# Two small groups at the ends of the prologue's modulation, an earlier norm of the latents, and a last product over four rows at once

## The diff under test

The modulation of the prologue goes in five groups of 2, 4, 4, 4 and 2 column blocks. A small group needs 8 loads (4 pairs) instead of 16, each load holding two blocks of rows; its four kinds of values are turned with another constant (`gathering`). The weight chunks of the down-projection are laid out to match, the number of loads and chunks stays. The four small constant loads move between the fourth and fifth load of `early_w`. VectorE normalises four tiles before the first modulation and the other 28 after it. In the latents' norm ScalarE takes the keys' square root between the second and third square of the queries, and one split of a chunk on VectorE moves behind the reciprocal. In the FFN, the split of the last pair's last chunk moves behind the pair's product, and the low splits under the wide norms come at later tiles (`WIDE_LO`). At the end ScalarE multiplies x by the last gain as each block is finished, and VectorE multiplies by the reciprocal root over 4, 4, 4, 2 and 2 blocks at once; each is stored at once. The core of the diff:

```diff
 
 QUARTERS = 4
 QK = KT // QUARTERS
-MODS_EARLY = 2 * QUARTERS
-
-
-N_EARLY = QUARTERS * KT
-C_KR = 4 * QUARTERS
+GROUPS = (2, 4, 4, 4, 2)
+K0 = [sum(GROUPS[:g]) for g in range(len(GROUPS) + 1)]
+A0 = [4 * k for k in K0]
+MODS_EARLY = 2 * len(GROUPS)
+
+
+N_EARLY = A0[-1]
...
+        WIDE_HI, WIDE_LO = (1, 3, 6, 9, 11, 13), (4, 6, 8, 11, 13, 16)
         PART_ADA = (0, 1, 4, 5)
+        OUT_ROWS = ((0, 4), (4, 8), (8, 12), (12, 14), (14, 16))
         SPREAD = ((1, 5), (6, 10), (11, 16))
...
                 load_early(a)
             sp.dma_start(gain_s[:, :, :], gains).then_inc(small_in, 16)
             sp.dma_start(lgain_s[:, :, :], lat_gains).then_inc(small_in, 16)
             sp.dma_start(bias_s[:, :, :], ada_b).then_inc(small_in, 16)
             sp.dma_start(rope_s[:, :], rope).then_inc(small_in, 16)
+            for a in range(EARLY_RING // 2, EARLY_RING):
+                load_early(a)
+            for c in range(K0[1]):
+                load_chunk(c, c)
             for a in range(EARLY_RING, N_EARLY):
                 sp.wait_ge(early_used, a - EARLY_RING + 1)
                 load_early(a)
-                g, i = a // KT, a % KT - 12
-                if g and i >= 0:
-                    follow_split(4 * g + i - RING, i)
-                elif i == 3:
-                    for c in range(RING):
-                        load_chunk(c, c)
+                for g in range(1, len(GROUPS)):
+                    c = K0[g] + a - (A0[g + 1] - GROUPS[g])
+                    if K0[g] <= c < K0[g + 1]:
+                        if c < RING:
+                            load_chunk(c, c)
+                        else:
+                            follow_split(c - RING, c % RING)
             follow_split(C_KR - RING, 0)
             follow_split(C_KR - RING + 1, 1)
...
-                sp.dma_start(outT[:, 4 * q:4 * q + 4, :], h_pre[:, 4 * q:4 * q + 4, :]).then_inc(stored, 16)
-            sp.wait_ge(stored, 64)
+            for q, (m0, m1) in enumerate(OUT_ROWS):
+                sp.wait_ge(out_done, q + 1)
+                sp.dma_start(outT[:, m0:m1, :], h_pre[:, m0:m1, :]).then_inc(stored, 16)
+            sp.wait_ge(stored, 16 * len(OUT_ROWS))
 
...
                 for r in range(4):
                     piece_squares(n, r)
             std(1, NTOK)
-            rows(0)
-            split(0, 0)
-            for g in range(QUARTERS):
+            for g, size in enumerate(GROUPS):
+                rows(g)
+                if size == 2:
+                    split(K0[g], K0[g])
                 first_ready(g)
-                for j in range(2 * QK):
+                for j in range(2 * size):
                     first_hi(g, j)
-                    if g == 0 and j == 1:
-                        split(1, 1)
-                split(4 * g + 2, 4 * g + 2)
-                split(4 * g + 3, 4 * g + 3)
-                if g < QUARTERS - 1:
-                    split(4 * g + 4, 4 * g + 4)
-                    split(4 * g + 5, 4 * g + 5)
-                    rows(g + 1)
+                    if size == 2 and j == 1:
+                        split(K0[g] + 1, K0[g] + 1)
+                if size == 4:
+                    split(K0[g] + 2, K0[g] + 2)
...
+            cq_square(0)
+            cq_square(1)
+            std(2, NTOK)
+            cq_square(2)
+            cq_square(3)
             split(C_HEAD, C_HEAD)
-            std(2, NTOK)
             split(C_HEAD + 1, C_HEAD + 1)
...
+
+                def last_residual(m):
+                    residual_square(Y0 + KT, 2 * layer + 1, (norm_summed, after), m)
+                    if layer:
+                        act.mul(h_pre[:, m, :], x[:, m, :], gain_s[:, 4, m:m + 1]).then_inc(gained, 1)
+
...
             def first_mods(g):
 
-                ks = slice(QK * g, QK * g + QK)
+                ks = slice(K0[g], K0[g + 1])
                 dve.wait_ge(rows_turned, g + 1)
-                first = bank[6][:, 0:2 * 2 * KT].rearrange("p (k m s) -> p m k s", m=2, s=2)
-                dve.tensor_tensor(mod_c[:, :, ks], first[:, :, ks, 1], bias_s[:, 0:2, ks], ALU.add).then_inc(mod_done, 1)
-                dve.tensor_tensor(mod[:, 0:2, ks], first[:, :, ks, 0], bias_s[:, 0:2, ks], ALU.add).then_inc(mod_done, 1)
+                if GROUPS[g] == 4:
+                    first = bank[6][:, 4 * K0[g]:4 * K0[g + 1]].rearrange("p (k m s) -> p m k s", m=2, s=2)
+                else:
+                    first = bank[6][:, 4 * KT:4 * KT + 16].rearrange("p (m k s) -> p m k s", m=2, k=2)
+                dve.tensor_tensor(mod_c[:, :, ks], first[:, :, :, 1], bias_s[:, 0:2, ks], ALU.add).then_inc(mod_done, 1)
+                dve.tensor_tensor(mod[:, 0:2, ks], first[:, :, :, 0], bias_s[:, 0:2, ks], ALU.add).then_inc(mod_done, 1)
...
             def kv_normalise():
 
                 invert(2, NTOK)
+                split(C_HEAD, C_HEAD % RING)
                 dve.wait_ge(norm_summed, NRM_Q + 1)
...
-            for g in range(QUARTERS):
-                for j in range(2 * QK):
-                    normalised(g, j)
+            for j in range(2 * GROUPS[0]):
+                normalised(0, j)
             dve.wait_ge(small_in, 16 * 4)
-            split(0, 0)
-            for g in range(QUARTERS):
+            for g, size in enumerate(GROUPS):
                 first_mods(g)
-                for j in range(2 * QK):
+                if size == 2:
+                    split(K0[g], K0[g] % RING)
+                for j in range(2 * size):
                     first_lo(g, j)
-                    if g == 0 and j == 1:
-                        split(1, 1)
-                split(4 * g + 2, 2)
-                split(4 * g + 3, 3)
-                if g < QUARTERS - 1:
-                    split(4 * g + 4, 0)
-                    split(4 * g + 5, 1)
+                    if size == 2 and j == 1:
+                        split(K0[g] + 1, (K0[g] + 1) % RING)
+                if g == 0:
+                    for later in range(1, len(GROUPS)):
+                        for j in range(2 * GROUPS[later]):
+                            normalised(later, j)
+                if size == 4:
+                    split(K0[g] + 2, (K0[g] + 2) % RING)
+                    split(K0[g] + 3, (K0[g] + 3) % RING)
+                if g + 1 < len(GROUPS) and GROUPS[g + 1] == 4:
+                    split(K0[g + 1], K0[g + 1] % RING)
+                    split(K0[g + 1] + 1, (K0[g + 1] + 1) % RING)
             for a in range(BEFORE):
...
+                        split(c + 7, (c0 + 3) % RING)
+
+                def up(i, c, Pn, f, ada_ops, extra=None, last=False):
                     for s in range(2):
                         ada_ops(i, s)
-                        pair(c + 8 * i + 4 * s, Pn + 2 * i + s, f + 2 * i + s, 2 * i + s, s, extra if s else None)
+                        pair(c + 8 * i + 4 * s, Pn + 2 * i + s, f + 2 * i + s, 2 * i + s, s, extra if s else None,
+                             last and s == 1)
 
                 def both(late):
...
-                dve.scalar_tensor_tensor(h_pre[:, m, :], x[:, m, :], gain_s[:, 4, m:m + 1], rstd[:, 0:SEQ],
-                                         ALU.mult, ALU.mult).then_inc(pre_done, 1)
+            for m0, m1 in OUT_ROWS:
+                every = rstd[:, 0:SEQ].unsqueeze(1).broadcast_to([P, m1 - m0, SEQ])
+                dve.wait_ge(gained, m1)
+                dve.tensor_tensor(h_pre[:, m0:m1, :], h_pre[:, m0:m1, :], every, ALU.mult).then_inc(out_done, 1)
 
 
...
-
-                g, k = a // KT, a % KT
-                if g and k == 0:
+            def early_pair(g, i):
+
+                a, size = A0[g] + 2 * i, GROUPS[g]
+                if g and i == 0:
                     pe.wait_ge(rows_out, g)
                 for e in range(2):
                     pe.wait_ge(early_in[(a + e) % EARLY_RING], 16 * ((a + e) // EARLY_RING + 1))
                 for q in range(4):
-                    mm = pe.matmul(bank[7][32 * q:32 * q + 32, :], silu_z[:, k + q // 2, :],
+                    k = 2 * i + q // 2 if size == 4 else 4 * i + q
+                    mm = pe.matmul(bank[7][32 * q:32 * q + 32, :], silu_z[:, k, :],
                                    early_slot(a + q // 2)[:, q % 2 * 512:(q % 2 + 1) * 512],
-                                   start=(k == 0), stop=(k == KT - 2))
+                                   start=(i == 0), stop=(i == 2 * size - 1))
                 mm.then_inc(early_used, 2)
 
...
                     latent_kv(g, t, kk)
                 for t in (2 * half, 2 * half + 1):
                     mm = latent_cq(g, t, kk)
-                if kk == QK - 1:
+                if kk == 3:
                     mm.then_inc(chunk_used, 2)
 
-            def last_keys(half):
-
-                g = QUARTERS - 1
-                pe.wait_ge(lo_done, 4 * g + 2 * half + 1)
-                for kk in range(QK):
-                    if half == 0:
-                        pe.wait_ge(h_ready, 2 * (QK * g + kk + 1))
-                    for t in (2 * half, 2 * half + 1):
```

(125 more changed lines are left out.)

43 lines of the change are left out of this document (21 added, 22 removed).

## The program it belongs to

```python
def _ada(cond, w, b):
    m = jax.nn.silu(cond) @ w + b
    m = m.reshape(m.shape[:-1] + (N_MOD, D_MODEL))
    return jnp.split(m, N_MOD, axis=-2)
...
def _mla_down(h, w_dqkv):
    d = h @ w_dqkv
    return d[..., :Q_LORA], d[..., Q_LORA:Q_LORA + KV_LORA], d[..., Q_LORA + KV_LORA:]
...
        hx = _modulate(_rmsnorm(x, norm1_g[i]), sh1, sc1)
...
            hc = _modulate(_rmsnorm(ctx, norm1_g[i]), csh1, csc1)
...
        x = x + g1 * yx
        x = x + g2 * _conv_ffn(_modulate(_rmsnorm(x, norm2_g[i]), sh2, sc2),
                               ffn_w_up[i], ffn_conv_w[i], ffn_conv_b[i], ffn_w_down[i])
...
    return _rmsnorm(x, final_norm_g)
```

## The kernel as it stood

| what | before |
|---|---|
| median of 3 runs | 2102.63 us (2102.53 to 2104.52) |
| the profiled execution's own time | 2102.22 us |
| its span | 2100.4 us |
| TensorE busy | 2044.4 us (97%) |
| VectorE busy | 1610.9 us (77%) |
| ScalarE busy | 1046.2 us (50%) |
| HBM read | 544.16 MB |
| share of TensorE in the chain that ended last | 86% |

### One profiled run, no edit

How to read it: one execution, slowest core, us unless ns; L and a number is a source line. 1 busy time by engine, 2 the same in 40 slices (tenths; PEclk the granted TensorE clock), 3 DMA queues, 4 the chain that set the end, 5 groups by cost and what they waited for, 6 DMA issues and landing times.

```text
span 2100.4 us, 44911 instructions
## 1 busy us (share of the span) xinstructions
PE 2044.4 (97%) x17136; PEld 1972.5 (94%) x17136; DVE 1610.9 (77%) x1892; ACT 1046.2 (50%) x1489; POOL 79.4 (4%) x63
## 2 busy tenths in 40 slices
PE   6999999999999999999999999999999999999997
PEld 4688888998999999999999989999999999999997
DVE  4348889898888888988888868898886665546665
ACT  4446656545555555333455443465555553335552
POOL 0000000130000000000000301100000000000012
PEclk8999999999999999999999999999999999999999
DMA  9974566796888888899888818868876555555563
GB/s 382 400 281 151 201 238 232 278 382 211 299 299 294 303 301 292 349 388 377 305 295 294 295 57 296 324 220 299 291 239 192 191 188 194 195 190 191 191 195 125
DMA packets 127805, 547.37 MB, mean 261 GB/s; under 512 B 14576, under 2 KB 15088, under 8 KB 107120
## 3 DMA queue, kind: packets, MB, share of 16 engines
q1 hardware_dynamic: 127728, 546.31, 73.2%
HBM read 544.16 MB, written 2.10 MB: 260 GB/s over the span
## 4 chain that ended last, share of the span: by engine, by line
PE 86%; DVE 8%; DMA 2%; ACT 2%; issue 1%; SPq 0%; DVEq 0%; ACTq 0%
PE bank L1417 27%; PE bank L1419 26%; PE bank L1418 26%; DVE acc L897 3%; DMA early<-early_w 2%; DVE w_lo L870 1%; PE bank L1515 1%; PE bank L1423 1%; PE bank L1425 1%; PE bank L1424 1%; PE bank L1502 1%; DVE negmax L1073 1%; DVE pt_lo L874 1%; DVE rstd L918 0%; ACT prob L644 0%
## 5 line engine op out<-in xcount | busy, mean ns | idle before, releaser
L870 DVE TENSOR_TENSOR w_lo<-raw,w_hi 128x1024 fp32r<-128x1024 f32 x642 | 788.0, 1239 | 198.8 <-ACT w_hi L512 195.5
L512 ACT CAST w_hi<-raw 128x1024 fp32r<-128x1024 f32 x642 | 673.0, 1051 | 524.1 <-PE bank L1419 398.2
L1417 PE MATMUL bank<-h_hi,w_hi 128*128 128x256 f32 x3216 | 892.3, 277 | 2.8 <-DVE h_lo L1202 2.7
L1418 PE MATMUL bank<-h_lo,w_hi 128*128 128x256 f32 x3216 | 890.8, 277 | 0.0
L1419 PE MATMUL bank<-h_hi,w_lo 128*128 128x256 f32 x3216 | 890.8, 277 | 0.0
L1417 PEld LDWEIGHTS bank<-h_hi,w_hi 128*128 128x128 f32 x3216 | 605.4, 188 | 5.9 <-issue 3.4
L1418 PEld LDWEIGHTS bank<-h_lo,w_hi 128*128 128x128 f32 x3216 | 604.6, 188 | 0.2 <-issue 0.2
L1419 PEld LDWEIGHTS bank<-h_hi,w_lo 128*128 128x128 f32 x3216 | 604.4, 188 | 0.0
L1417 PE MATMUL bank<-a_hi,w_hi 128*128 128x256 f32 x1408 | 390.1, 277 | 2.0 <-DVE a_lo L874 2.0
L1419 PE MATMUL bank<-a_hi,w_lo 128*128 128x256 f32 x1408 | 389.5, 277 | 0.0
L1418 PE MATMUL bank<-a_lo,w_hi 128*128 128x256 f32 x1408 | 389.4, 277 | 0.0
(11 more groups left out here) (198 smaller groups left out, 1995.0 us busy)
## 6 DMA issues: line engine op xcount, KB each, us to landing
raw<-weights SPq DMA_DIRECT2D x642, 512.0 KB, 4.9
ada<-ada_late SPq DMA_DIRECT2D x159, 1024.0 KB, 5.2
early<-early_w SPq DMA_DIRECT2D x64, 512.0 KB, 8.6
ctx_s<-ctxT SPq DMA_DIRECT2D x4, 512.0 KB, 5.3
x<-xT SPq DMA_DIRECT2D x4, 512.0 KB, 8.5
outT<-h_pre SPq DMA_DIRECT2D x4, 512.0 KB, 2.6
dft_s<-dft SPq DMA_DIRECT2D x1, 1040.0 KB, 8.2
ada_first<-ada_late SPq DMA_DIRECT2D x1, 1024.0 KB, 11.6
```

The costliest lines, as they stand in the source:

```text
L512: act.copy(w_hi[:, slot, :], raw[:, slot, :]).then_inc(hi_done, 1)
L870: dve.tensor_tensor(w_lo[:, slot, :], raw[:, slot, :], w_hi[:, slot, :].bitcast(f32), ALU.subtract)\
L1417: pe.matmul(out, wh, hi_part, start=first, stop=False)
L1418: pe.matmul(out, wh, lo_part, start=False, stop=False)
```

## On the chip

New time over old: 0.9963, so close to no change.

The changed kernel takes 2091.23 us (median of 6 runs, 2089.65 to 2094.79). The kernel before took 2102.63 us in its first three runs and 2101.8 us over six, three of them made beside the changed kernel. The ratio is 0.9963, with a 95% interval of 0.9952 to 0.9974: on 2101.8 us that is 7.8 us less, between 5.5 and 10.1 us. The two medians lie further apart, 10.6 us, as three of the six runs of the kernel before (2102.53 to 2104.52 us) were made earlier than the three beside the changed kernel (2097.2 to 2101.07 us). The profiled execution took 2089.65 us, with a span of 2087.8 us. Its span is 12.6 us shorter than that of before; the experiments show that not all of this comes from the change.

The account below looks back on a forecast made before the run. The prediction took TensorE to bound the kernel nearly everywhere, in the prologue together with the loads. Its terms, 5.5, 2.0, 1.8 and 0.5 us, sum to 9.8 us: 2102.6 - 9.8 = 2092.8, given as 2093 us, 2087 to 2099.

Parts of the forecast that it names:

- Two to three units fewer behind the last load: Prologue: 7 to 8 units of down-projection instead of 10 stand behind the last `early_w` load, taken as 5.5 us less.
- The latents' norm: Latents' norm: root taken earlier and split behind the reciprocal make VectorE's chain 2 to 4 us shorter, taken as 2.0 us.
- The end: Kernel's end: last products over wide rows take about 4.9 us instead of 6.42; with a smaller last store, 1.8 us.
- The moved splits in the FFN: FFN: the splits moved to later places were worth 0.5 us.
- The way to a slower kernel: Prologue: TensorE, waiting for the small group's h tiles, keeps clock 0.73 for 40 us more, costing 14 us; slower: chance 0.04.

## Review

### Why the prediction was right in size and wrong in its largest term

The time predicted was 2093 us, from 2102.6, and 2091.23 us was measured. Against the kernel before beside it, the change gave 7.8 us (5.5 to 10.1) where 9.8 were forecast. The sum is right; what it is made of is not, and that the errors cancel is luck: the largest term was too high and the smallest too low.

A few terms are used below. The prologue multiplies the modulation's weights (`early_w`) in groups of column blocks, four groups of four before and 2, 4, 4, 4 and 2 after; a pair is two loads of them. A unit is 18 matmuls of the down-projection, which needs the modulation of its blocks. A split on VectorE makes the low part of a weight chunk, 1.2 us. Two marks stand behind the prologue: the keys' sum of squares, which TensorE takes when the keys' part of the down-projection is done, and the first row maximum of the heads, some 37 to 40 us later.

**What made the kernel faster.** The main cause is a set of small waits behind VectorE, taken away in the latents' norm, under the norms ahead of the two FFNs and behind the last FFN pair, and shorter last products, rather than the new grouping. With everything but the groups the kernel already took 2094.07 us against 2099.49 us (0.9975, 0.9965 to 0.9986), 5.2 us less. The largest of these parts are the low splits under the FFNs' norms, moved from tiles 2 and 5 to tiles 4 and 6: over the traces with and without them the stretch behind the first norm falls from 25.1 to 26.0 us to 23.8 to 24.6 us, and that behind the second from 27.9 to 28.6 us to 26.5 to 27.4 us, about 1.5 and 1.7 us by the means, 3.2 us together. That is the upper end, since the kernels with them carry other edits too, but for one, whose stretches are only 0.5 to 1.2 us shorter. TensorE's own waits for the low parts of h fell by 1.6 to 2.0 us in the two norms together, from 1.0 to 1.4 us to 0.4 us in the first and from 1.7 to 0.7 us in the second. These are the waits of the second, in the kernel before and in the changed one:

```profile
PE bank L1417 <- DVE h_lo L1202: 1.7, 2, 1.0
PE bank L1458 <- DVE h_lo L1237: 0.7, 1, 0.7
```

By itself that edit measured 0.9989 (0.9977 to 1.0001), 2.3 us less, with 0 still inside the interval. The latents' norm gives 1.1 us, the last pair 1.1 us in layer 1 (TensorE's wait of 1.0 us for `a_lo` is gone) and nothing in layer 0 (there that wait is gone too, but one of 1.2 us for `x` stands in its place), and the end 1.2 us: 5.0 to 6.6 us with the splits. These last three were not run one by one; they are read from the traces of all kernels with and without them.

**"Two to three units fewer behind the last load: 5.5 us."** This step failed. The order did change as it says: behind the last product on `early_w` stood 174 matmuls of the down-projection up to the keys' sum of squares before and 132 after, 22.7 and 17.1 us. But the step took the last load as what releases the end of the prologue. The last load landed at 119.7 us in both traces, and its last product started at 121.8 us before and at 128.3 us after, since TensorE had other work in its order until then. So the 5.7 us taken from behind it came back ahead of it. The engine's own work is what ends the prologue: by 80 us it had started 380 matmuls before and 374 after, and from there to the keys' sum of squares it was idle 1.6 us of 64.7 before and 0.4 us of 65.5 after. Only idle time taken away could count. Up to 80 us that was 17.0 us after and 19.4 us before, of which the clock may have taken part back: it was 0.75 from 60 to 80 us where it had been 1.00.

**Where the idle time stayed.** A small first group lets the down-projection start early, but the second group's eight pairs still have to land at the pace of the loads, with only four units' worth of products to lay between them. TensorE stood 4.1 us in one wait there, and at 53 us its granted clock fell to 0.50 (the 1.2 GHz level) until 70 us. The window ahead of the fall and four windows from 50 us on, in the changed kernel:

```profile
48.00:53.00 5.00, 1.27 (x12) 0.19 (x8) 2.45 (x2) 1.70 (x2) 0.00 (x0) 1.00 1.03 411
50.00:55.00 5.00, 0.95 (x10) 0.23 (x8) 1.22 (x1) 1.04 (x1) 0.00 (x0) 0.80 1.02 408
55.00:60.00 5.00, 4.30 (x24) 1.99 (x16) 0.44 (x4) 1.44 (x3) 0.00 (x0) 0.50 1.03 408
60.00:65.00 5.00, 4.10 (x20) 0.46 (x16) 2.13 (x5) 5.00 (x11) 0.00 (x0) 0.50 1.03 408
65.00:70.00 5.00, 4.39 (x22) 2.48 (x19) 3.19 (x5) 4.00 (x7) 0.00 (x0) 0.50 1.02 408
```

The Trainium skill, "TensorE: Matmul & The Clock Gate", section "HAM oscillation — how this bites in real kernels", describes this pattern, waits for loads that drop the clock again and again. The trace agrees: the clock fell at 29 us and at 53 us, the second time with 1.27 us of work in the 5 us ahead.

With a unit behind each pair from the second one of the third group on, instead of four pairs first, the idle time turned up from 80 to 100 us (1.5 us) and the time stayed at 2091.35 us. Keeping the clock at 1.00 with 40 more matmul instructions gave 2093.72 us; they took some 20.6 us of the engine and pushed 25 of the kernel's own matmuls behind 80 us, so that run doesn't show what the clock is worth.

**What stays open.** The time of the groups. By themselves they measured 0.9985 (0.9973 to 0.9998), 3.1 us less (0.4 to 5.7), and the whole change gave 2.6 us more than the change without them (7.8 against 5.2). No trace shows the first row maximum earlier for them: 182.3 us with them and 182.2 us without in otherwise equal kernels, 185.0 us against 184.0 to 186.5 us in the others. One trace each, with 2.4 us between two traces of one kernel, can't settle it. By the times it is near 3 us, less than the 5.5 us forecast and with wide bounds; where such a gain would come from is not shown.

**"The latents' norm: 2.0 us."** The mechanism was right, the root taken earlier and the split behind the reciprocal; the size was 1.1 us. The reciprocal came 3.4 us earlier, but the wait for the first low keys was not shortened: 3.7 us before, 3.8 us after. What went was the 0.9 us wait for the rope keys' copy, absent from the waits of every kernel with the new norm. In the kernel before it was:

```profile
PE bank L1582 <- DVE kro L964: 0.9, 1, 0.9
```

**"The end: 1.8 us."** 1.2 us. The products fell from 6.42 to 4.70 us as estimated (4.9). The smaller last store brought nothing: from the last product to the end it took 2100.4 - 2097.4 = 3.0 us before and 2087.8 - 2084.3 = 3.5 us after. From issue to landing the last store of 512 KB took 2.6 us, the one of 256 KB 3.1 us, issued 0.6 us behind another where the stores before were 1.6 us apart. What makes the smaller one slower is not shown.

**"The moved splits in the FFN: 0.5 us."** The most under-sized term: 1.6 to 3.2 us under the norms ahead of the FFNs and 1.1 us behind the last pair of layer 1. The idle time of VectorE in front of the first of these splits, 0.72 us in layer 0, was in the trace and was not looked for.

**The way to a slower kernel** forecast that TensorE's low clock would last 40 us more, for 14 us. It lasted from 29 to 36 and from 53 to 70 us, 23.9 us, where before it had lasted from 30 to 51, 20.4 us. So it grew by 3.5 us and not by 40, and the pairs at 54 us and from 58 to 68 us came at the pace of the loads.

### What to carry to other kernels

When two resources are both near full, removing a dependency on one of them buys only the idle time of the other (19.4 us up to 80 us here, 17.0 after the change); before sizing the gain, count the work that the engine will have issued by a late mark, before and after the change. Then read the short waits in the stages that were not the aim: an in-order engine which makes small pieces on the critical path should not hold a large split ahead of its data, and moving two such splits by two tiles and by one gave 1.6 to 3.2 us here, the most of the small parts. Count what filler work costs the engine before reading its effect on the clock: 40 instructions were 80 matmuls here. And take a second trace of the unchanged kernel before explaining a few microseconds between two profiles.

### What the runs showed of the hardware

In the Fourier layer's map the same matmuls on the same code ran at two paces at a granted clock of 1.00: 512 in 60 us (0.117 us apart, a mean of 282 ns each) in two of eight traces and 532 (0.113 us, 276 ns) in six. Over the 768 matmuls of that stage it is 90.2 against 86.8 us, so 3.4 of the 12.6 us between the spans of the two first profiles are not the change's. The slower pace also came in the last product of layer 1's down-projection in one trace, of the kernel with the low splits alone moved: 87 matmuls in 10 us and a mean of 281 ns against 91 and 276 ns, 2.4 us over that product. What sets the pace was not found; the second trace of the kernel before shows only that it isn't the code.

On VectorE, sixteen products of 256 columns took 6.42 us and five products over the same 4096 columns, three of 1024 and two of 512, took 4.70 us, although their second operand was one row read several times. The difference over eleven instructions, 1.72 / 11 = 0.156 us, is an estimate of what one instruction less saved; it also holds a change of operation, as the sixteen multiplied by the gain too. The durations of the five, shortest, median and longest, give the fixed part without that:

```profile
L1449 DVE TENSOR_TENSOR h_pre<-h_pre,rstd x5: 684/1218/1224, 2079.6 to 2083.6; 128x1024 f32<-128x1024 f32 x3, 128x512 f32<-128x512 f32 x2
```

512 columns more took 1218 - 684 = 534 ns more, so 684 - 534 = 150 ns of each are an estimate of the fixed cost. The Trainium skill, "VectorE: DVE Perf Modes", section "The TRN2 errata — SBUF-src ops pay a fixed extra latency per instruction", gives the duration of a float32 `tensor_tensor` add of N columns as (N + 151) / 0.96 ns and 691 ns as measured for 512. By that formula, an estimate, 1024 columns take 1224 ns and the fixed part is 157 ns. The products here agree with it within 1% in their durations.
